# Hybrid decoder layer on eight cores: 32 state-only tiles of x read by channel, and the attention norm's root behind the output projection

### What does this kernel compute?

```python
def rms_norm(x, g):
    xf = x.astype(jnp.float32)
    y = xf * lax.rsqrt(jnp.mean(xf * xf, axis=-1, keepdims=True) + NORM_EPS)
    return (y * g.astype(jnp.float32)).astype(x.dtype)

...
        hn = rms_norm(h, ln1_g[i])
        proj = hn @ w_in[i] + b_in[i]
        q = proj[..., :Q_COLS].reshape(b, l, N_Q_HEADS, HEAD_DIM)
        k = proj[..., Q_COLS:Q_COLS + KV_COLS].reshape(b, l, N_KV_HEADS, HEAD_DIM)
        v = proj[..., Q_COLS + KV_COLS:Q_COLS + 2 * KV_COLS].reshape(b, l, N_KV_HEADS, HEAD_DIM)
        u = proj[..., Q_COLS + 2 * KV_COLS:]
        q = partial_rotary(q, pos)
        k = partial_rotary(k, pos)
        attn = sliding_window_gqa(q, k, v, sinks[i])
        y = jax.nn.gelu(s5_ssm(u, ...))
        ssm = y * jax.nn.sigmoid(y @ w_glu[i] + b_glu[i])
        mix = jnp.concatenate([rms_norm(attn, g_attn[i]), rms_norm(ssm, g_ssm[i])], axis=-1)
        h = h + mix @ w_out[i]
        h = h + conv_ffn(rms_norm(h, ln2_g[i]), w_up[i], conv_w[i], conv_b[i], w_down[i])
    return rms_norm(h, lnf_g)
```

### What does the change do?

Tiles 32 to 63 are also given to the kernel in a second order, `xc`, with channels on the partitions. GpSimd issues a transfer for each of them that casts f32 to bf16 on the way into one of eight buffers (`hx`, in the place of `hnT[0]`), and TensorE multiplies these raw values by the weights of u. The rows of x are still loaded and squared, and the root is applied when VectorE takes u out of PSUM, in one operation with the bias (pre-multiplied by the flag of the window, `bubf`). The normalisation, the transposes and the copy of these tiles go. In the attention the division by the denominator writes bf16 at once, ScalarE takes the sum of squares from it into a column of `acol`, and the scaling by the root goes; the transposition into `qT` comes one step earlier. All 17 roots are taken at the end of the gate, and multiply the attention's half of the output projection when the residual is added. The halo block's eight values are moved between partitions by a small matmul. Some semaphores are shared under new names, which changes no order.

```diff
+ND = 32
...
+    xc = din("xc", [NT - ND, 128, D])
...
-    sst = [f32(f"sst{i}", 2) for i in range(3)]
+    sst_ = f32("sst", 16)
+    sst = [sst_[:, 2 * i:2 * i + 2] for i in range(8)]
     R_T = top[0]
+    hx = [hnT[0].rearrange("p c t b -> p (c t b)")[:, i * 1024:(i + 1) * 1024] for i in range(8)]
+    bubf = [hnb[1 + i].bitcast(F32) for i in range(2)]
...
-    att = f32("att", 512)
-    attb = [bf(f"attb{i}", 512) for i in range(1)][0]
+    attb = [bf(f"attb{i}", 512) for i in range(2)]
+    attj = bf("attj", 512)
...
-    ast = f32("ast", 2)
-    ass, arstd = ast[:, 0:1], ast[:, 1:2]
+    acol = f32("acol", 18)
...
-        if step == "tile":
+        if step == "tile" and n < ND:
...
-        if step == "late" and 0 <= n - 4 < 17:
-            tp_user.append(("att_mix", n - 4))
+        if step == "late" and 0 <= n - 3 < 17:
+            tp_user.append(("att_mix", n - 3))
...
-            e.wait_ge(*at("hnT", t))
+            e.wait_ge(*at("hnT", t) if t < ND else at(f"xc_in{t % 8}", t))
             if t >= 2:
                 e.wait_ge(*at("u_out", t - 2 if t <= NA else t - 1))
             h = hnT[h_buf(t // 8)]
             for dc in range(8):
-                ins = e.matmul(ps[u_bank(t)], h[:, dc, t % 8, :], winu[:, dc, :], start=(dc == 0), stop=(dc == 7))
+                ins = e.matmul(ps[u_bank(t)], h[:, dc, t % 8, :] if t < ND else hx[t % 8][:, dc * 128:(dc + 1) * 128], winu[:, dc, :], start=(dc == 0), stop=(dc == 7))
...
-            e.wait_ge(*at("att_sq", n - 1) if n > 0 else at("u_out", NA - 1))
+            e.wait_ge(*at("att", n - 1) if n > 0 else at("u_out", NA - 1))
...
-            e.wait_ge(*at("att_hn", n))
+            e.wait_ge(*at("att", n))
             o = tp_bank(("att_mix", n))
             for c in range(4):
-                ins = e.transpose(o[:, c * 128:(c + 1) * 128], attb[:, c * 128:(c + 1) * 128], ident_b)
+                ins = e.transpose(o[:, c * 128:(c + 1) * 128], attb[n % 2][:, c * 128:(c + 1) * 128], ident_b)
...
+        e.matmul(ps[2][0:8, 438:439], swapj[:, 56:64], acol[:, 0:1], start=True, stop=True).then_inc(*up("acol", 0))
...
         def square(t):
             s = t % 3
+            st_ = sst[t % 8]
             e.wait_ge(*at(f"x_in{s}", t))
-            if t >= 3:
-                e.wait_ge(*at("hn_tp", t - 3))
-            e.activation(hnb[s], xt[s], AF.Square, scale=1.0 / 32, accum_out=sst[s][:, 0:1]).then_inc(*up("sq", t))
+            if 3 <= t <= ND:
+                e.wait_ge(*at("hn_tp", t - 3 if t < ND else 30))
+            if t >= 8:
+                e.wait_ge(*at("u_out", t - 8))
+            e.activation(hnb[s] if t < ND else hnb[0], xt[s], AF.Square, scale=1.0 / 32, accum_out=st_[:, 0:1]).then_inc(*up("sq", t))
             e.wait_ge(*at("sq", t))
-            e.activation(sst[s][:, 1:2], sst[s][:, 0:1], AF.Ln, bias=epst).then_inc(*up("ln", t))
+            e.activation(st_[:, 1:2], st_[:, 0:1], AF.Ln, bias=epst).then_inc(*up("ln", t))
             e.wait_ge(*at("ln", t))
-            e.activation(sst[s][:, 1:2], sst[s][:, 1:2], AF.Exp, scale=-0.5).then_inc(*up("rstd", t))
+            e.activation(st_[:, 1:2], st_[:, 1:2], AF.Exp, scale=-0.5).then_inc(*up("rstd", t))
...
-                turned(n)
+                if n < ND:
+                    turned(n)
...
-                e.wait_ge(*at("att_sq", n - 3))
-                e.activation(arstd, ass, AF.Ln, bias=epst).then_inc(*up("att_ln", n - 3))
-                e.wait_ge(*at("att_ln", n - 3))
-                e.activation(arstd, arstd, AF.Exp, scale=-0.5).then_inc(*up("att_rstd", n - 3))
-            if step == "late" and 0 <= n - 4 < 17:
-                e.wait_ge(*at("att_tp", n - 4))
-                e.activation(qTt[:, :, (n - 4) * 128:(n - 3) * 128], psb[4 + tp_at["att_mix", n - 4] % 2][:, 0:512].rearrange("p (c t) -> p c t", c=4),
-                             AF.Copy).then_inc(*up("att_mix", n - 4))
+                e.wait_ge(*at("att", n - 3))
+                e.activation(attj, attb[(n - 3) % 2], AF.Square, scale=512.0 ** -0.5, accum_out=acol[:, n - 3:n - 2]).then_inc(*up("att_sq", n - 3))
+                e.wait_ge(*at("att_tp", n - 3))
+                e.activation(qTt[:, :, (n - 3) * 128:(n - 2) * 128], psb[4 + tp_at["att_mix", n - 3] % 2][:, 0:512].rearrange("p (c t) -> p c t", c=4),
+                             AF.Copy).then_inc(*up("att_mix", n - 3))
...
+        e.activation(acol[:, 1:17], acol[:, 1:17], AF.Sqrt, bias=epst).then_inc(*up("ars", 1))
+        e.wait_ge(*at("acol", 0))
         e.wait_ge(*end("gcol"))
+        e.activation(acol[0:8, 17:18], ps[2][0:8, 438:439], AF.Sqrt, bias=epst[0:8]).then_inc(*up("ars", 0))
...
+            if t >= ND:
+                e.wait_ge(*at("rstd", t))
+                if t == ND:
+                    e.wait_ge(*at("bias_q", 0))
+                e.scalar_tensor_tensor(ub[s % 2][:, :, t % 8, :], ps[u_bank(t)].rearrange("p (g c) -> p g c", g=G), sst[t % 8][:, 1:2],
+                                       bubf[WIN[s] // 2].rearrange("p (g c) -> p g c", g=G), ALU.mult, ALU.add).then_inc(*up("u_out", t))
+                return
...
+            if n > 1:
+                e.wait_ge(*at("att_tp", n - 2))
+                e.wait_ge(*at("att_sq", n - 2))
+            e.tensor_tensor(attb[n % 2].rearrange("p (h d) -> p h d", h=8), ps[7].rearrange("p (h d) -> p h d", h=8),
                             rden[n % 2].unsqueeze(2).to_broadcast([128, 8, 64]), ALU.mult).then_inc(*up("att", n))
-            e.wait_ge(*at("att", n))
-            e.scalar_tensor_tensor(ps[7], att, 1.0 / 512, att, ALU.mult, ALU.mult, accum_out=ass).then_inc(*up("att_sq", n))
...
-                if 0 <= n - 4 < 17:
-                    e.wait_ge(*at("att_rstd", n - 4))
-                    if n > 4:
-                        e.wait_ge(*at("att_tp", n - 5))
-                    e.tensor_scalar(attb, att, arstd, None, ALU.mult).then_inc(*up("att_hn", n - 4))
...
-            if step_ == "tile" and n + 1 < NT:
+            if step_ == "tile" and n + 1 < ND:
                 norm(n + 1)
+            if step_ == "tile" and n == ND:
+                e.wait_ge(*at("hn_tp", ND - 1))
+                for i in (1, 0):
+                    e.tensor_scalar(bubf[i], bub, flags[:, i:i + 1], None, ALU.mult).then_inc(*up("bias_q", i))
...
+        for i, t in ((1, acol[:, 1:17]), (0, acol[0:8, 17:18])):
+            e.wait_ge(*at("ars", i))
+            e.reciprocal(t, t).then_inc(*up("ars_inv", i))
...
-                e.tensor_tensor(h, ps[4 + 2 * hf][0:r, :], h, ALU.add).then_inc(*up("res", (n, hf)))
+                e.scalar_tensor_tensor(h, ps[4 + 2 * hf][0:r, :], acol[0:r, n:n + 1] if n else acol[0:r, 17:18], h, ALU.mult, ALU.add).then_inc(*up("res", (n, hf)))
...
+        def channels(t):
+            if t == ND:
+                e.wait_ge(*at("u_acc", ND - 9))
+                e.wait_ge(*at("acc", max(b for b, u in enumerate(acc_user) if u[1][0] == WIN[ND // 8 - 2])))
+            if t >= ND + 8:
+                e.wait_ge(*at("u_acc", t - 8))
+            e.dma_start(out=hx[t % 8], in_=xc[t - ND]).then_inc(*up(f"xc_in{t % 8}", t, 16))
         for step, n in PLAN:
+            if step == "tile" and ND <= n:
+                for t in range(ND, ND + 4) if n == ND else (n + 3,):
+                    if t < NT:
+                        channels(t)
...
-                e.wait_ge(*at("hn", t - 3))
+                e.wait_ge(*at("hn" if t - 3 < ND else "sq", t - 3))
...
+        xcv = xwv.reshape(8, 8, 128, D)[list(WIN)].reshape(64, 128, 8, 128)[ND:].transpose(0, 3, 2, 1).reshape(NT - ND, 128, D)
+        m.update(xw=xwv, xc=np.ascontiguousarray(xcv), xo=np.ascontiguousarray(x[b, q * QT:(q + 1) * QT]), xh=xh, flags=fl, ropec=rc, ropes=rs,
```

More of the change, by code:

```diff
@@ L49, in last @@
         return 1 if self.known is None else self.known.n[name]
-SEMS = """sig gsum consts consts2 bub_in warm memo w_in0 w_in1 w_in2 w_in3 w_in4 w_in5 w_vec w_pool x_in0 x_in1 x_in2 sq ln rstd hn hn_tp hnT u_acc u_out
+SEMS = """sig gsum consts consts2 bub_in warm memo w_in0 w_in1 w_in2 w_in3 w_in4 w_in5 w_vec w_pool x_in0 x_in1 x_in2 x_in3 sq ln rstd hn hn_tp hnT u_acc u_out
 z_tp z_act z_vec z_edge acc rope_in0 rope_in1 rope_a rope_b rope_add v_out v_tiles
 prep_v prep_a lb_b lb_a lb_x lb_tp lb pw_keep
-score mx neg expo esk esk_exp den rden pT pt0 pt1 pv att att_sq att_ln att_rstd att_hn att_tp att_mix
+score mx neg expo esk esk_exp den rden pT pt0 pt1 pv att att_sq att_tp att_mix
+acol ars ars_inv
 cl_in cl_b cl_a cl ly2 kt kt_out t_zero t_put
 arg ang sin absv cos decay coef bu_pre pre swap state st_copy bu rot_v rot_sum scan rot y_acc y_out gelu g_out g_outb y_in y_in0 y_in1 y_in2 y_in3 y_bf y_bf1
-wg_in0 wg_in1 wg_in2 g2_in w_glu w_out glu gate gated gsq gss gms gcol gstd grs mix_s xr_in0 xr_in1 xr_in2 xr_in3 proj res res_sq
+g2_in w_glu w_out glu gate gated gsq gss gms gcol gstd grs mix_s xc_in0 xc_in1 xc_in2 xc_in3 xc_in4 xc_in5 xc_in6 xc_in7 bias_q proj res res_sq
 res_std res_rstd res_hn res_tp hn2T hs_out0 hs_out1 hs_out2 hs_out3
```

(33 more changed lines are left out.)

14 lines of the change are left out of this document (5 added, 9 removed).

### What does the profiler show before the change?

One profiled execution on the slowest core, in us unless ns is written; L12 is line 12 of the kernel. 1 busy time (PEld: TensorE's weight loads), 2 busy tenths in 40 slices (PEclk: granted clock), 3 DMA queues, 4 the chain that ended last, 5 costly groups with the idle time before them and its releaser, 6 DMA issues.

```text
span 1230.4 us, 20405 instructions; the slowest of 8 cores (1223.5 to 1230.4 us)
## 1 busy us (share of the span) xinstructions
PE 974.5 (79%) x5984; PEld 517.6 (42%) x5984; DVE 879.9 (72%) x1427; ACT 668.8 (54%) x1319; POOL 349.0 (28%) x261
## 2 busy tenths in 40 slices
PE   3789999777868642343326898999999999999997
PEld 1355544334444421121112444555555555544443
DVE  3466779888978659999848598888888888722232
ACT  4786433567768743665356355666666666511111
POOL 0523444533420010000009100555556555500000
PEclk9999999788879975655659899999999999999999
DMA  8964223211111203213770275322332223233232
GB/s 253 296 172 138 76 80 91 65 53 36 53 52 53 70 18 54 56 13 69 173 219 21 85 240 173 154 103 104 114 140 107 104 103 125 79 118 109 103 103 103
DMA packets 46412, 131.62 MB, mean 107 GB/s; under 512 B 13832, under 2 KB 18312, under 8 KB 43088
## 3 DMA queue, kind: packets, MB, share of 16 engines
q1 hardware_dynamic: 45568, 127.96, 33.2%
q0 software_dynamic: 736, 2.36, 0.7%
HBM read 107.67 MB, written 20.99 MB: 105 GB/s over the span
## 4 chain that ended last, share of the span: by engine, by line
PE 58%; DVE 19%; issue 10%; ACT 6%; DMA 4%; POOL 1%; DVEq 1%; SPq 1%; ACTq 0%; POOLq 0%
PE psum L759 25%; PE psum L785 12%; PE psum L534 6%; PE psum L567 5%; PE psum L734 3%; DMA xt<-xw 3%; DVE mx L1069 2%; ACT pbf L820 2%; ACT hnT L813 1%; ACT hnb L799 1%; DVE xr L1375 1%; DVE wv L1306 1%; PE psum L523 1%; PE psum L590 1%; DVE P L1313 1%
## 5 line engine op out<-in xcount | busy, mean ns | idle before, releaser
L759 PE MATMUL psum<-hn2T,wub 128*128 128x412 bf16 (+1 forms) x1760 | 306.6, 337 | 1.3 <-ACT hn2T L968 1.3
L759 PEld LDWEIGHTS psum<-hn2T,wub 128*128 128x128 bf16 x1760 | 171.6, 98 | 135.7 <-issue 1.4
L1401 DVE SCALAR_TENSOR_TENSOR accv<-psum,cw_s,accv 128x410 f32<-128x410 f32 (+1 forms) x220 | 140.8, 640 | 50.0 <-ACT accv L986 50.0
L785 PE MATMUL psum<-wdb,actT 128*128 128x512 bf16 x704 | 152.1, 379 | 0.0
L1494 POOL TENSOR_TENSOR actT<-accg,accv 128x410 bf16<-128x410 f32 (+1 forms) x110 | 116.3, 1058 | 118.6 <-ACT accg L991 115.1
L534 PE MATMUL psum<-winu,hnT 128*128 128x512 bf16 x512 | 132.0, 404 | 17.5 <-ACT hnT L813 15.3
L1401 DVE SCALAR_TENSOR_TENSOR accg<-psum,cw_s,accg 128x410 f32<-128x410 f32 (+1 forms) x220 | 139.8, 635 | 5.6 <-ACT accg L986 5.6
L986 ACT ACTIVATE accv<-psum,cb_s,cw_s 128x410 f32<-128x410 f32 (+1 forms) x110 | 76.2, 693 | 72.1 <-PE psum L759 68.6
L813 ACT ACTIVATE hnT<-psum 128x1024 bf16<-128x1024 bf16 x64 | 65.3, 1020 | 78.6 <-PE psum L523 78.6
L785 PEld LDWEIGHTS psum<-wdb,actT 128*128 128x128 bf16 x704 | 68.9, 98 | 82.9
L986 ACT ACTIVATE accg<-psum,cb_s,cw_s 128x410 f32<-128x410 f32 (+1 forms) x110 | 76.3, 693 | 32.5 <-PE psum L759 29.6
(11 more groups left out here) (225 smaller groups left out, 1654.6 us busy)
## 6 DMA issues: line engine op xcount, KB each, us to landing
xt<-xw SPq DMA_DIRECT2D x64, 512.0 KB, 4.1
wus<-wup SPq DMA_DIRECT2D x22, 1024.0 KB, 6.8
wds<-wdown SPq DMA_DIRECT2D x22, 512.0 KB, 4.7
xr<-xo SPq DMA_DIRECT2D x16, 512.0 KB, 4.4
hs<-xr SPq DMA_DIRECT2D x16, 512.0 KB, 3.0
hr<-hs SPq DMA_DIRECT2D x16, 512.0 KB, 4.2
out<-ob SPq DMA_DIRECT2D x16, 512.0 KB, 2.9
wst<-win SPq DMA_DIRECT2D x15, 512.0 KB, 7.8
```

The costliest lines, as they stand in the source:

```text
L759: ins = e.matmul(ps[(2 * k + gv) % 8][:, 0:n + 2], wgt[:, dc, gv * 128:(gv + 1) * 128], hn2T[:, dc, t0:t0 + n + 2], start=(dc == 0), stop= ...
L785: ins = e.matmul(ps[b], actT[:, f, n * 128:(n + 1) * 128], wdb[:, f, hf * 512:(hf + 1) * 512], start=(f == 0), stop=(f == NFC - 1))
L1401: e.scalar_tensor_tensor(a, ps[(2 * k + gv) % 8][:, 1 - i:n + 1 - i], cw3[:, ch, 1 - i:2 - i], a, ALU.mult, ALU.add).then_inc(*up("tap", ( ...
```

### How long did it take before?

| what | value |
|---|---|
| time, median of 3 executions | 1234.84 us (1233.47 to 1248.62) |
| the profiled execution, span of the slowest core | 1230.4 us |
| spans of the eight cores in it | 1223.5 to 1230.4 us |
| mean granted TensorE clock of the cores | 0.896 to 0.904 of full speed |
| busy in the span: TensorE, VectorE, ScalarE, GpSimd | 974.5, 879.9, 668.8, 349.0 us |
| tiles 32 to 63 | from about 182 to 440 us |
| attention steps | from about 230 to 415 us |
| end of the first phase | about 446 us |
| load of a tile of x, 512 KB, issue to landing | 4.1 us (median of 64) |
| rotary table, 256 KB, issued by GpSimd, issue to landing | 3.0 us (median of 4) |

### Faster or slower?

The kernel now needs 0.77% less time.

The changed kernel takes 1226.41 us in the median of 20 executions (1222.35 us at the least) against 1234.32 us before (1232.27 us at the least); the ratio is 0.9923, with a 95% interval of 0.9902 to 0.9945. That is a gain of some 9 us, under a third of the 30 us forecast. In some executions, and in the profiled one of the changed kernel on cores 2 and 3, cores ran slow at a lower granted clock: times here are medians of all executions, ratios compare those without it, rows of the changed kernel are of core 7 as before, and means over cores leave cores 2 and 3 out.

The account below looks back on a forecast made before the run. Bounds taken: VectorE up to 346 us, ScalarE and TensorE to 415, then a chain across engines. Gains of 17, 7, 5 and 4 us against costs of 2 and 1 make 30 us: 1205 us, 1188 to 1224 in 8 cases of 10.

Parts of the forecast that it names:

- no transfer came so late: Way to be slower: late casting transfers cost TensorE some 2 us more per tile than saved, about 1300 us; slower 0.08.
- Ten attention steps: First phase up to 346 us: 10.8 attention steps, each 1.6 us shorter, 17 us gained.
- times 1.6 (of the 1.93, the rest lost to new waits): Per attention step up to 346 us: 1.93 us of work leaves VectorE, of which 1.6 us was counted as gain.
- the remaining ring of maximum, exponentials and scores: Attention steps: the serial maximum, eight exponentials and scores were estimated to still fit under 9 us.
- Six steps behind them: Attention steps from 346 to 415 us: six steps, each 1.2 us shorter, 7 us gained.
- Tiles 32 to 39: First phase, tiles beside the rotary jobs: 4 us gained.
- the wait for the first direct tiles: Start of the tiles read by channel: a wait costing 2 us, set against the gains.
- Last tiles: End of the first phase, 415 to 446 us: turn and copy leave the chain across engines, 5 us gained.
- Output projection: Later phase: the root applied behind the output projection costs about 1 us.

### Why was the prediction wrong?

The forecast was 1205 us, 30 us less; the kernel took 1226.41 us, and the gain was 9.1 us in the span. Lengths of stretches are means over six of the eight cores (0, 1 and 4 to 7) in the profiled executions. What the forecast said of the work was right: the operations went, VectorE's load in the attention steps fell, and no transfer came so late that the kernel grew slower. What failed is the worth of a freed microsecond, and the main cause is a wait of VectorE for GpSimd that the change moved onto the path.

**Ten attention steps: 17 us forecast, 7.9 us measured. This is the main miss.** The step that failed counted the steps up to 346 us "times 1.6 (of the 1.93, the rest lost to new waits)": it took the busy time of VectorE (100.39 of 116 us) for its own work, and the remaining ring of maximum, exponentials and scores to fit under 9 us. Part of that busy time was waiting. GpSimd builds products for the scan's weights in these steps, and while its product runs, a small operation of VectorE with two inputs in SBUF stands still (here called the lock): `negm`, the negative of the maximum on eight numbers a partition, took 2.36 us beside it and 0.17 us without it. In the kernel before, `negm` was over just ahead of the product, and the wait fell on `esk`, the small operation behind it (1.20 us in the mean): ScalarE could begin its exponentials, and only VectorE lost time. The change took work off VectorE, so that the maximum no longer followed directly on VectorE's own product but waited for the scores (idle ahead of it: 13.6 us in all, against 2.6). Now `negm` met the product: its mean went from 0.23 to 1.29 us, and it stands in the ring of maximum, `negm`, exponentials and scores, 9.71 us long where it was watched. Holding GpSimd back until `esk` was done brought `negm` to 0.17 us and the ten steps of the changed kernel from 102.4 to 86.3 us, and the time to 1207.9 us against 1233.22 us before. The same wait in the kernel before was worth 7.2 us in these steps. So with the lock out of the way of the small operations in both kernels the change is worth 16.8 us there; as it was made, the lock took 8.9 us of that. That 16.8 us is close to the forecast is in part luck: in the kernel before with GpSimd held back the lock passed to the attention's square and scaling (0.90 and 0.73 us instead of 0.70 and 0.48), and the change takes these waits away with the operations. The attention half of the change without the direct tiles (tiles 32 to 63 read by channel) bears the account out: the wait stayed with `esk` (1.10 us, `negm` 0.33), and the ten steps were as short as with the whole change, 101.4 us.

The Trainium skill, page "SBUF — State Buffer", section "Who interferes with whom", says that a VectorE instruction with two SBUF inputs contends with a GpSimd instruction that reads SBUF, and that issue order decides who is blocked. On the first the traces agree: `negm` ended with GpSimd's product within 0.02 us, while the maximum, which reads PSUM, kept its 2.29 us beside GpSimd's other product. On the order they agree for `esk` in the kernel before, which began 0.06 us behind the product it waited for. For `negm` in the changed kernel the recorded starts don't show it: it began 0.38 us ahead of the product, inside the issue of a casting transfer, and waited for the product's end. The issue was not what held it: with GpSimd held back another small operation with two inputs in SBUF (`rden`) began inside such an issue, 0.47 us ahead of the product, and took its 0.16 us. So the product holds VectorE from a little ahead of its recorded start.

**Six steps behind them: 7 us forecast, 2.2 us measured.** The step that failed is "six steps after that at 1.2 us", for which the forecast gives no working; it had named ScalarE and TensorE as the limit there and counted what they lose. One of these sizes was misread: 0.225 us is the mean length of transposes that overlap, and eight of them were taken as 1.8 us a tile, but the same row's busy time, 16.6 us for 208, is 0.64 us a tile. In the chain of waits of the changed kernel the steps are bound by ScalarE in order: maximum, exponentials, the tile's square (1.05 us), its root, the attention's square, the copy to `qT`, then transposes and the next exponentials.

```profile
...
376.79 2.04 ACT pbf L829 x9
...
378.93 1.05 ACT hnb L808 x2
...
381.08 0.19 ACT attj L871
381.27 0.49 ACT qT L873
...
381.90 0.62 PE psum L595 x8
...
```

The new square (0.62 us and 0.19 us to read its sum) stands right ahead of the copy in that chain, where it eats most of the 1.02 us of the copy that went. That is read from the chain and was not tried apart. With GpSimd held back these steps took 53.5 us in the changed kernel and 56.0 in the kernel before, 2.5 us apart, so the lock isn't what is missing here. Why the remaining 4.5 us did not come is thus argued from the chain, not shown.

**Tiles 32 to 39: 4 us gain and 2 us wait forecast, 4.3 us loss measured up to the first maximum.** Both steps failed: the wait for the first direct tiles, put at 2 us, and the gain of 4 us. The first casting transfer is issued by GpSimd behind a sum of rotary terms and two table loads, landed 5.66 us after its issue, and TensorE waited 4.4 us for it. Then the eight products took 2.66 us (core 7), where others of the stretch take 1.73. Busy time and granted clock (the column after POOL), first of the kernel before, then of the changed one:

```profile
core 7: us, PE busy (x) PEld busy (x) DVE busy (x) ACT busy (x) POOL busy (x), PEclk, DMA share, GB/s
160.00:168.00 8.00, 8.00 (x57) 4.34 (x56) 5.15 (x8) 3.44 (x6) 3.67 (x3) 1.00 0.52 150
168.00:176.00 8.00, 8.00 (x44) 3.76 (x42) 4.79 (x6) 2.94 (x6) 2.48 (x1) 1.00 0.13 49
...
```

```profile
core 7: us, PE busy (x) PEld busy (x) DVE busy (x) ACT busy (x) POOL busy (x), PEclk, DMA share, GB/s
160.00:168.00 8.00, 3.98 (x19) 1.60 (x17) 6.13 (x10) 0.00 (x0) 5.77 (x8) 1.00 0.83 195
168.00:176.00 8.00, 7.59 (x34) 3.73 (x35) 3.26 (x5) 3.71 (x8) 1.52 (x2) 0.79 0.80 124
...
```

TensorE, busy for 8.00 of 8 us before, was busy for 3.98 us, and in the next 8 us its granted clock was 0.79 in the mean, so a part of them ran at 1.2 GHz instead of 2.4. The attention half without direct tiles had only 1.1 us of this loss, and with one transfer issued ahead of the sum the stretch took 82.1 us, as before (81.9). So the wait and what followed from it is some 4 us, and the forecast gain did not come even without it. What stood there instead is a wait of VectorE for the second pair of rotary tables of this stage, which land late beside the casting transfers: 0.3 us before, 3.3 us in the changed kernel, 4.4 us with the one transfer moved. No run took that wait away, so that it eats the gain is not shown. Moving four transfers ahead made the first pair of tables late instead (VectorE waited 6.5 us for it, against 2.6 in the changed kernel and 2.9 before) and gained nothing. The Trainium skill, page "DMA: Bandwidth & Descriptors", section "SWDGE vs HWDGE vs iDMA", says that a cast in a transfer can only be issued from GpSimd; so these transfers stand in GpSimd's order of work. The trace agrees that they stand there: the first was issued behind a sum and two table loads. No run here issued them elsewhere.

**Last tiles: 5 us forecast, 5.5 us measured.** Right, and for the reason given: the turn and its copy left the chain, and a tile takes 2.96 us (1.90 of product, 0.76 of taking u out, the rest hand-overs). The attention half alone left this stretch at 50.0 us.

**Output projection: 1 us forecast, 2.1 us measured.** The root is applied in the ring of projection and residual, where an addition of 0.69 us became an operation of 0.75 us; a tile of the ring is 0.12 us longer in the chain (4.49 against 4.37 us), 1.9 us over 16 tiles.

### What carries over to other kernels?

A small operation with an odd mean length is waiting inside its busy time: look for the engine that ends at the same moment, and subtract the wait before you count an engine as full. When work leaves a full engine, write down the ring that then closes the step, and ask which other engine's work, queue or in-order neighbour now falls into it; the cure may be one wait more, on the other engine. A first transfer of a new kind has to be priced at the place in its issuer's order where it stands, with the idle time and the lower clock that its consumer gets, and with what it makes late behind it.

### What did the runs show that was not expected?

One wait more on GpSimd made the changed kernel 18.0 us faster, more than the change itself (9.1 us), and also the kernel before by 9.1 us. Moving the first four casting transfers ahead took most of a wait of 4.4 us from TensorE and lengthened VectorE's wait for the rotary tables from 1.4 to 5.3 us (core 7), without a gain in time, while moving one of them gained 4 us of that stretch.
